# A state space scan over steps of four tokens, formed and read by matrix products, in a decoder kernel on eight cores

## The chip, the cores and the metric

The kernel runs on the eight cores of one Trainium2 chip, four on each of its two dies. Every core runs the same program on its own window of tokens and writes 32 of the 256 output rows. The metric is the device time in microseconds of the slowest core; lower is better. A core has TensorE (PE; its weight loads are shown apart as PEld), VectorE (DVE), ScalarE (ACT), GpSimd (POOL) and SyncE (SP), which issues most transfers; all transfers of a core go over its 16 DMA engines.

## The reference, cut to what matters

The model has two layers. Layer 0 is a diagonal complex state space mixer followed by a product-key expert mixer, layer 1 a windowed attention followed by another expert mixer. The change touches the condition vectors and the mixer of layer 0:

```python
cond = silu(c) @ w_cond + b_cond                      # 16 vectors of 1024; the first two modulate layer 0's norm
h = rmsnorm(x) * (1 + scale) + shift
u = h @ w_in                                          # 64 groups of 16 channels
# lb: 64 complex states a group, bb/c: complex input and output matrices
bu = einsum('gpc,sgc->sgp', bb, u)
x_s = lb * x_(s-1) + bu_s                             # associative scan over 256 tokens
y = real(einsum('gcp,sgp->sgc', c, x)) + d * u
y = gelu(y); y = y * sigmoid(y @ w_glu + b_glu); out = y @ w_out
```

## The kernel before, in words

Everything is f32, with features on the 128 partitions and the core's window of T = 256 tokens on the free axis; only its last 160 (`KEYS_N`) are needed behind the scan. Each engine has a hand-written order, tied to the others by semaphores. An f32 matrix product is two records on PE, each with a weight load and a matmul.

**Condition vectors.** `w_cond` is read as 128 blocks of 512 KB, one for each column of 128 values. The first 12 (`PE_COLS`) go over PE (`first_column`, L1431): the block is the weight, one column of silu(c) moves. Four more of the first 16, and all others, go over VectorE (`cond_column`, L902), one multiply-and-sum of 128x1024 each. After the first 20, 39 "early" columns (`EARLY_COLS`) are loaded by SP between the weight blocks, as many behind each block as `EARLY_WITH` (L95) says, into places that the scan or VectorE sets free; the rest follow during the experts.

**Tables.** For each of 32 pairs of groups (`PAIRS`; a pair's 128 complex states fill the partitions) the kernel makes cosine and sine of state angle times token, 32 x 256 each: GpSimd multiplies (L593), ScalarE scales (`turns`, L710) and takes sines (`trig`, L716), VectorE reduces the angles (L999 on). GpSimd forms the scaled input matrices, PE turns them (L1453).

**Scan.** `u` comes from PE (`w_in_part`, L1457), and ScalarE copies it out. For each pair PE forms the 128 states' inputs for 256 tokens (`bu_of`, L1476), ScalarE copies them (L767), VectorE (`m1_of`, L1039) and GpSimd (`m2_of`, L615) multiply by cosine and sine, VectorE combines (L1073, L1074), scans the real and the imaginary part over 256 tokens (L1086, L1087, a real scan with the decay), and VectorE (`p1_of`, L1049) and GpSimd (L633) turn the result back for 160 tokens. PE reads it with four products (L1508 to L1511); four pairs make one chunk of 128 channels, to which VectorE adds d * u (`y_of`, L1051). VectorE's order is `s5_round` (L1063), one pair after another.

**Behind the scan.** `w_glu`, `w_out` and the query weights `peer_wq` come in eight blocks each through a ring of four places (`load_block`, L486: block n waits for the product of block n - 4); PE's products are `product` (L1410). VectorE gates, adds the residual and forms early columns in between (`GLU_COLS`, `OUT_COLS`, `QUERY_COLS`). Then comes the first routing (`route(0)`), and GpSimd starts to gather expert rows. SP works through its list in order, so a wait ahead of one load holds all later ones.

## Time and profile before

| | us |
|---|---|
| median of three runs (1134.98 to 1139.75) | 1139.37 |
| the profiled execution | 1140.21 |
| its span on the slowest core (the eight: 1074.1 to 1138.2) | 1138.2 |
| busy: VectorE 66% | 746.8 |
| busy: PE 56% | 636.4 |
| busy: GpSimd 51% | 578.2 |
| moved from HBM, 269 GB/s on average | 306 MB |

The span is cut at points of the order of work: the first two vectors stand at 69 us, the scan's pairs run from 86 to 236 us, gate and output products follow to 282, the queries to 319, and from 331 on come the gathers of expert rows, which fill the rest with attention in between. Busy shares of the whole span mix these stages; each is read by itself.

### The profile page before, as it was taken

Reading aid. Unit: us, or ns where it says so; the run is one execution under the profiler, and the core shown is the slowest. Engines: PE = TensorE matmul, PEld = TensorE weight load, DVE = VectorE, ACT = ScalarE, POOL = GpSimd, SP = SyncE. Lnnn points to the kernel's source line nnn. Section 1 sums busy time; section 2 is a strip of 40 time slices with the busy share of each in tenths; the row PEclk is TensorE's granted clock in tenths of the full one; section 3 lists DMA queues with packets and bytes.
Section 4 is the critical chain, followed back from the end, with each engine's and each line's share of the span. In section 5 each row is a group of like instructions: output and inputs, shape, how many; then the busy total and the mean of one; then the engine's idle time right before and its main releaser. Section 6 shows DMA issues by size and latency. Waiting matters only on the chain.

```text
span 1138.2 us, 8288 instructions; the slowest of 8 cores (1074.1 to 1138.2 us)
## 1 busy us (share of the span) xinstructions
PE 636.4 (56%) x2434; PEld 319.8 (28%) x2434; DVE 746.8 (66%) x1519; ACT 148.6 (13%) x250; POOL 578.2 (51%) x470
## 2 busy tenths in 40 slices
PE   5968788698831197047604670096402965720287
PEld 5945445388720032011202120021100212320012
DVE  8989999975767742884285818680177506777911
ACT  6742111111120010010001000000000001120000
POOL 5404555400028876865687628874377600028871
PEclk9567979678765587569856975599955997555599
DMA  8463322159999999999999988899999996879995
GB/s 262 166 189 125 111 75 93 56 175 321 317 326 325 328 326 332 324 331 327 319 329 313 321 253 293 266 329 327 331 329 317 311 336 222 273 280 300 314 288 192
DMA packets 85292, 305.91 MB, mean 269 GB/s; under 512 B 10496, under 2 KB 11264, under 8 KB 84864
## 3 DMA queue, kind: packets, MB, share of 16 engines
q0 software_dynamic: 55296, 200.30, 54.0%
q1 hardware_dynamic: 28368, 102.17, 26.8%
q10 hardware_dynamic: 1584, 2.92, 1.0%
q8 instruction: 19, 0.31, 0.1%
q14 instruction: 25, 0.20, 0.1%
HBM read 306.27 MB, written 0.13 MB: 269 GB/s over the span
## 4 chain that ended last, share of the span: by engine, by line
DMA 31%; PE 20%; DVE 15%; issue 13%; POOL 6%; ACT 1%; DVEq 0%; POOLq 0%
DMA big<-u_tab,big 19%; DMA big<-v_tab,big 9%; PE bank L1571 9%; POOL big L650 5%; PE bank L1416 4%; DVE wz L1074 2%; PE bank L1637 1%; PE bank L1615 1%; DVE p L1049 1%; PE bank L1651 1%; DMA ring<-peer_wq 1%; DVE zz L1087 1%; DVE pT_before L1183 1%; DVE m L1042 1%; DMA cond_late<-w_cond 1%
## 5 line engine op out<-in xcount | busy, mean ns | idle before, releaser
L1571 PE MATMUL bank<-big 128*32 128x512 f32 x768 | 282.9, 654 | 378.2 <-DVE big L1193 334.0
L650 POOL DMA_INDIRECT big<-u_tab,big x192 | 246.0, 1281 | 326.2 <-issue 148.2
L650 POOL DMA_INDIRECT big<-v_tab,big x192 | 228.6, 1190 | 80.3 <-issue 49.9
L1183 DVE SCALAR_TENSOR_TENSOR big<-big 128x1024 bf16<-128x1024 f32 x96 | 117.5, 1224 | 174.7 <-DMA big<-u_tab,big 174.1
L1571 PEld LDWEIGHTS bank<-big 128*32 128x32 f32 x768 | 65.6, 115 | 581.9 <-DVE big L1193 335.0
L1183 DVE SCALAR_TENSOR_TENSOR pT_before<-big 128x1024 bf16<-128x1024 f32 x96 | 117.6, 1225 | 36.1 <-DMA big<-u_tab,big 35.5
L1416 PE MATMUL bank<-big,ring 128*128 128x160 f32 x384 | 68.5, 347 | 8.6 <-ACT big L697 6.0
L1416 PEld LDWEIGHTS bank<-big,ring 128*128 128x128 f32 x384 | 65.2, 227 | 12.9 <-issue 9.1
L633 POOL TENSOR_TENSOR p<-zz,big 128x320 f32<-128x320 f32 x32 | 30.2, 942 | 73.9 <-DVE zz L1087 73.9
L620 POOL TENSOR_TENSOR m<-bu,big 128x512 f32<-128x512 f32 x32 | 46.1, 1441 | 36.4 <-ACT bu L767 36.4
L904 DVE SCALAR_TENSOR_TENSOR big<-big,c_row 128x1024 f32<-128x1024 f32 x42 | 50.5, 1219 | 13.6 <-DMA big<-w_cond 13.5
L1466 PE MATMUL bank<-big,ring 128*128 128x256 f32 x128 | 42.6, 471 | 7.4 <-DVE big L1033 7.4
L1201 DVE COPY big<-bank 128x512 f32<-128x512 f32 x3 | 2.1, 691 | 67.7 <-PE bank L1571 66.9
L1436 PE MATMUL bank<-c_col,big 128*128 128x1 f32 x192 | 38.9, 340 | 13.2 <-DMA big<-w_cond 13.2
L904 DVE SCALAR_TENSOR_TENSOR cond_late<-cond_late,c_row 128x1024 f32<-128x1024 f32 x34 | 40.2, 1220 | 5.3 <-DMA cond_late<-w_cond 5.1
L1436 PEld LDWEIGHTS bank<-c_col,big 128*128 128x128 f32 x192 | 38.9, 316 | 13.2 <-issue 13.1
L1485 PE MATMUL bank<-big 32*128 32x256 f32 x128 | 41.2, 456 | 1.6 <-ACT big L703 1.6
L810 ACT ACTIVATE act_gelu<-big 128x32 f32<-128x32 f32 x6 | 1.4, 229 | 307.2 <-DVE pT_before L1183 307.2
L1049 DVE TENSOR_TENSOR p<-zz,big 128x320 f32<-128x320 f32 x32 | 39.9, 1248 | 0.0
L904 DVE SCALAR_TENSOR_TENSOR cring<-cring,c_row 128x1024 f32<-128x1024 f32 x30 | 35.7, 1224 | 5.0 <-DMA cring<-w_cond 5.0
L818 ACT COPY big<-bank 128x512 f32<-128x512 f32 x11 | 6.0, 588 | 251.3 <-PE bank L1571 244.6
L1074 DVE TENSOR_TENSOR wz<-m 128x256 f32<-128x256 f32 x32 | 36.6, 1145 | 0.0
(244 smaller groups left out, 887.3 us busy)
## 6 DMA issues: line engine op xcount, KB each, us to landing
big<-w_cond SPq DMA_DIRECT2D x54, 512.0 KB, 7.3
cond_late<-w_cond SPq DMA_DIRECT2D x34, 512.0 KB, 11.5
cring<-w_cond SPq DMA_DIRECT2D x30, 512.0 KB, 10.9
ring<-w_in SPq DMA_DIRECT2D x8, 512.0 KB, 7.9
ring<-w_glu SPq DMA_DIRECT2D x8, 512.0 KB, 3.6
ring<-w_out SPq DMA_DIRECT2D x8, 512.0 KB, 7.1
ring<-peer_wq SPq DMA_DIRECT2D x8, 512.0 KB, 12.1
big<-peer_wq SPq DMA_DIRECT2D x8, 512.0 KB, 16.3
```

The lines of the kernel that those rows point to most:

```text
L620: nc.gpsimd.tensor_tensor(m2[:, k], bu[:, k], bc(sinT, pr), ALU.mult).then_inc(s_m2, 1)
L633: nc.gpsimd.tensor_tensor(p2[:, q % 2, :, 0:KEYS_N], zz[:, q % 2, :, SEE], bc(sinT, pr, SEE), ALU.mult)\
L650: nc.gpsimd.indirect_dma_start(gathered[:, n % GATHERS], None, (U_TAB if table == "u" else V_TAB)[g // SEEN], bass.IndirectOffsetOnAxis(id ...
L904: v.scalar_tensor_tensor(blk, blk, 1.0, c_row[:], ALU.mult, ALU.mult, accum_out=cond[:, col:col + 1])\
L1049: v.tensor_tensor(p1[:, k, :, 0:KEYS_N], zz[:, k, :, SEE], bc(cosT, pr, SEE), ALU.mult).then_inc(s_p1, 1)
L1074: v.tensor_tensor(wz[:, k, 1], m1[:, k, 1], m2[:, k, 0], ALU.subtract).then_inc(s_wz, 1)
L1183: v.scalar_tensor_tensor(dump[count % 2], gathered[:, k], 1.0, h_tok[:, g % 2], ALU.mult, ALU.mult, accum_out=act_sum[:, g % 2, s:s + 1]). ...
L1416: last = mm(bank[m % 2][:, 0:KEYS_N], ring[:, (AT[name] + m) % 4, kc], src[:, kc], start=kc == 0, stop=kc == KC - 1)
L1436: last = mm(bank[7][:, i:i + 1], cond0[k][:, kc * P:kc * P + P], c_col[:, kc:kc + 1], start=kc == 0, stop=kc == KC - 1)
L1466: last = mm(bank[m % 2][:, 0:T], ring[:, m % 4, kc], hT[:, kc], start=kc == 0, stop=kc == KC - 1)
L1485: last = mm(bank[2 + q][:, i * T:i * T + T], bbt[rows, ch, i], uT[rows, ch], start=True, stop=True)
L1571: done = mm(bank[SUM_BANKS[half]][part, :], spread[:, g % 2, s], gathered[:, k, half * 512:half * 512 + 512], start=s < QUAD, stop=s >= EX ...
```

## The change

The scan no longer goes over 256 tokens but over 64 steps of four (`STEP`, `STEPS_N`). With the powers of a state's factor up to the fourth, three sets of matrices are formed on the chip: `into_state` (what each of a step's four tokens adds to the state at its end), `c_wide` (how the output at each of four places reads the state before the step) and `direct` (how tokens of a step act on each other, with d on its diagonal). For each chunk of four pairs:

- PE forms the steps' inputs (`pulses`: 32 products of 32 rows by 64 columns).
- VectorE (`s5_round(ch)`) turns 128x512 by the angles, scans 128x256 with four times the decay, the decay zero at each pair's first step, and turns back only the 40 steps that are read.
- PE reads the steps (`outputs`: 32 products with 128 rows and 40 columns and 40 with 32 rows, 72 in all); ScalarE's gelu takes them straight from PSUM.

GpSimd has no part in it any more beyond zeroing; ScalarE spreads C into `c_wide` (`c_out`) and writes the decay (`decay_of`). The angle tables are 32 x 64. The tables for B and C come unpadded, half as large. For the first two condition vectors `w_cond` is read as 16 blocks of 128 rows by 1024 columns that move through PE while silu(c), padded to 32 columns, is the weight (`first_block`); the two rows are copied out and turned into columns by small products (`first_vector`). Between them PE turns the four sets of input matrices (`into_turns`). Now 16 columns come first and 43 early ones follow, with other places and another `EARLY_WITH`.

```diff
-PE_COLS = 12
-FIRST_COLS = 20
-EARLY_COLS = 39
+PE_COLS = 16
+FIRST_COLS = 16
+EARLY_COLS = 43
...
-EARLY_WITH = [0] * 7 + [5, 2, 2, 2, 5] + [0] * 5 + [1] * 10 + [2] * 4 + [0]
-GLU_COLS, OUT_COLS, QUERY_COLS = (1, 1, 1, 1, 1, 1, 1, 1), (2, 1, 1, 1, 1, 1, 1, 1), (1, 2, 2, 2, 2, 2, 1, 1)
-BEFORE_GLU, BEFORE_QUERY = 6, 3
+EARLY_WITH = [0] * 8 + [2, 0, 0, 5, 6, 2, 2, 2, 2, 2, 2] + [1] * 13
+GLU_COLS, OUT_COLS, QUERY_COLS = (1, 1, 1, 1, 2, 2, 1, 1), (1, 1, 1, 1, 1, 1, 1, 1), (1, 2, 1, 2, 1, 1, 1, 1)
+BEFORE_GLU, BEFORE_QUERY = 12, 3
...
+        early_place = [(cring[:, k], None) for k in range(OWN_COLS)] + [(scan_cols[:, k], None) for k in range(2)] + \
+            [(area(at, D), (s_direct, 1)) for at in (12288, 13312)] + \
+            [(gathered[:, k], (s_pulse, KC)) for k in range(5)] + [(gathered[:, k], (s_y, KC)) for k in range(5, 9)] + \
+            [(gathered[:, k], (s_cdone, 7)) for k in range(9, 11)]
...
+            act.wait_ge(s_zero, 4)
+            for g in range(2):
+                rows = slice(64 * g, 64 * g + 64)
+                nc.scalar.copy(c_wide[rows, 0, 0, :, 16 * g:16 * g + 16], c_in[rows, 0]).then_inc(s_cwide, 1)
+                nc.scalar.mul(c_wide[rows, 0, 1, :, 16 * g:16 * g + 16], c_in[rows, 1], -1.0).then_inc(s_cwide, 1)
+            act.wait_ge(s_powers, 1)
+            decay_of(0)
+            decay_of(1)
+            evacuate(0)
+            c_out(1)
+            evacuate(1)
+            evacuate(2)
+            c_out(2)
+            evacuate(3)
+            c_out(3)
+            evacuate(4)
+            c_out(4)
+            evacuate(5)
...
+            for i in range(STEP):
+                j = STEP - 1 - i
+                if i >= 2:
+                    dve.wait_ge(s_into, 4 * (i - 1))
+                for c in range(2):
+                    st.add(v.tensor_tensor(part[0][:, c], b_in[:, c], e_re[:, j].unsqueeze(2).broadcast_to(wide), ALU.mult))
+                    st.add(v.tensor_tensor(part[1][:, c], b_in[:, 1 - c], b_cross[:, j, c].unsqueeze(2).broadcast_to(wide),
+                                           ALU.mult))
+                st.sync()
+                for g in range(2):
+                    rows = slice(64 * g, 64 * g + 64)
+                    v.tensor_tensor(b_wide[i % 2][rows, :, :, 16 * g:16 * g + 16], part[0][rows], part[1][rows], ALU.add)\
+                        .then_inc(s_bwide, 1)
...
+            dve.wait_ge(s_trig, 2)
+            dve.wait_ge(s_cwide, 4 + 2 * STEP)
+            def s5_round(ch):
+                pairs = slice(4 * ch, 4 * ch + 4)
+                dve.wait_ge(s_pulse, ch + 1)
+                pulse = inner[:, :, 0:2 * STEPS_N].rearrange("p q (c k) -> p q c k", c=2)
+                in_all = [P, 4, 2, STEPS_N]
+                st.add(v.tensor_tensor(by_cos, pulse, cosT[:, pairs].unsqueeze(2).broadcast_to(in_all), ALU.mult))
+                v.tensor_tensor(by_sin, pulse, sinT[:, pairs].unsqueeze(2).broadcast_to(in_all), ALU.mult).then_inc(s_rot, 1)
+                st.sync()
...
+                st.add(v.tensor_tensor_scan(state[:, 0], by, turned[:, 0], 0.0, ALU.mult, ALU.add))
+                v.tensor_tensor_scan(state[:, 1], by, turned[:, 1], 0.0, ALU.mult, ALU.add).then_inc(s_scan, 1)
...
+            def pulses(ch):
+                pe.wait_ge(s_evac, ch + 1)
+                if ch:
+                    pe.wait_ge(s_rot, ch)
+                for c in range(2):
+                    for i in range(STEP):
+                        for q in range(4):
+                            rows = slice(32 * q, 32 * q + 32)
+                            last = mm(bank[2 + q][:, c * STEPS_N:c * STEPS_N + STEPS_N], into_state[rows, i, ch, c],
+                                      uT[rows, ch, i], start=i == 0, stop=i == STEP - 1)
+                last.then_inc(s_pulse, 1)
...
+            def outputs(ch):
+                pe.wait_ge(s_state, 2 * ch + 2)
...
+                for s in range(STEP):
+                    cols = slice(s * OUT_N, s * OUT_N + OUT_N)
+                    for c in range(2):
+                        for q in range(4):
+                            mm(out[32 * q:32 * q + 32, cols], c_wide[:, s + 1, c, 4 * ch + q], seen_state[ch % 2][:, c, q],
+                               start=c == 0, stop=False)
+                    for i in range(s + 1):
+                        for q in range(4):
+                            rows = slice(32 * q, 32 * q + 32)
+                            last = mm(out[rows, cols], direct[rows, ch, s - i], uT[rows, ch, i, FIRST_OUT:STEPS_N],
+                                      start=False, stop=i == s)
+                last.then_inc(s_y, 1)
...
+            for i in range(4):
+                first_block(i)
             for ch in range(KC):
                 sum_squares(0, ch)
+            for i in range(4, 8):
+                first_block(i)
+            into_turns(0)
+            for i in range(8, 11):
+                first_block(i)
+            into_turns(1)
+            first_vector(0)
...
+            w_in_product(0)
+            w_in_product(1)
+            pulses(0)
+            for m in range(2, 6):
+                w_in_product(m)
+            direct_kernels()
+            pulses(1)
+            w_in_product(6)
+            outputs(0)
+            pulses(2)
+            w_in_product(7)
+            outputs(1)
+            for ch in range(3, KC):
+                pulses(ch)
+                outputs(ch - 1)
+            outputs(KC - 1)
```

## Rows read from the trace of the kernel before

**Rows 1.** Stretches: us; busy us (instructions) of PE, PEld, DVE, ACT, POOL; clock; DMA share; GB/s.

```profile
0.00:69.23 69.23, 49.05 (x224) 46.10 (x224) 64.39 (x115) 48.68 (x66) 28.53 (x22) 0.75 0.69 213
...
69.23:86.16 16.93, 12.66 (x42) 9.34 (x42) 11.50 (x26) 4.21 (x5) 1.59 (x2) 0.70 0.60 180
...
86.16:235.93 149.77, 120.06 (x473) 72.08 (x473) 146.60 (x201) 24.64 (x46) 73.51 (x63) 0.80 0.28 93
...
235.93:258.00 22.07, 21.59 (x135) 21.31 (x135) 18.16 (x36) 4.77 (x10) 0.00 (x0) 0.84 0.69 201
...
258.00:282.00 24.00, 23.20 (x140) 22.68 (x139) 13.42 (x28) 4.18 (x10) 0.00 (x0) 0.81 1.00 322
...
282.00:319.30 37.30, 29.48 (x144) 24.57 (x143) 23.13 (x45) 5.30 (x18) 0.00 (x0) 0.73 1.00 323
```

**Rows 2.** Groups of VectorE in the scan: count, busy us, mean ns, idle time before.

```profile
L1049 DVE TENSOR_TENSOR p<-zz,big 128x320 f32<-128x320 f32 x32 | 39.9, 1248 | 0.0
...
L1074 DVE TENSOR_TENSOR wz<-m 128x256 f32<-128x256 f32 x32 | 36.6, 1145 | 0.0
...
L1042 DVE TENSOR_TENSOR m<-bu,big 128x512 f32<-128x512 f32 x32 | 22.8, 711 | 0.0
...
L1086 DVE TENSOR_TENSOR_SCAN zz<-sm,wz 128x256 f32<-128x256 f32 x32 | 21.7, 677 | 0.0
...
L1073 DVE TENSOR_TENSOR wz<-m 128x256 f32<-128x256 f32 x32 | 17.0, 533 | 0.0
...
L1054 DVE SCALAR_TENSOR_TENSOR big<-big,dcol,bank 128x160 f32<-128x160 f32 x7 | 2.4, 348 | 0.0
```

**Rows 3.** DMA issues behind the scan (count, KB, us), then the timeline of PE there.

```profile
big<-w_cond SPq DMA_DIRECT2D x19, 512.0 KB, 9.8
...
235.93 20.63 PE L1416 MATMUL bank<-big,ring 128*128 128x160 f32 x128
...
314.86 4.20 PE L1416 MATMUL bank<-big,ring 128*128 128x160 f32 x16 [1.78 <-DMA ring<-peer_wq]
```

**Rows 4.** Timeline to 90 us: start, length, engine, line, operation, tiles, shape, count.

```profile
8.88 1.47 ACTq L677 DMA_DIRECT2D big<-s_b  x2
...
29.43 28.49 PE L1436 MATMUL bank<-c_col,big 128*128 128x1 f32 x144
...
34.85 1.91 POOL L602 TENSOR_TENSOR big<-big,sm 128x1024 f32<-128x1024 f32 x1 [13.21 <-DMA bglu<-b_glu]
...
62.67 3.42 PE L1453 MATMUL bank<-ident,big 128*128 128x128 f32 x12 [3.79 <-ACT big L752]
...
69.23 0.17 DVE L1025 TENSOR_TENSOR cond<-bank,bcond 128x12 f32<-128x12 f32 x1
...
80.27 0.37 ACT L703 COPY big<-bank 128x256 f32<-128x256 f32 x1 [8.33 <-PE bank L1466]
```

**Rows 5.** Groups of ScalarE to 90 us: count, busy us, mean ns, idle.

```profile
L713 ACT ACTIVATE big<-tt,eps_sb,sm 128x256 f32<-128x256 f32 x32 | 16.1, 588 | 5.3 <-issue 5.3
...
L742 ACT ACTIVATE big<-big 128x1024 f32<-128x1024 f32 x1 | 1.0, 1048 | 0.0
```

**Rows 6.** Timeline of PE's small products and weight loads (PEld), from several stretches.

```profile
84.00 1.13 PE L1485 MATMUL bank<-big 32*128 32x256 f32 x4
...
86.12 1.14 PE L1485 MATMUL bank<-big 32*128 32x256 f32 x8
...
322.74 0.71 PEld L1533 LDWEIGHTS bank<-big 128*32 128x32 f32 x16
...
765.16 0.57 PEld L1581 LDWEIGHTS bank<-ident,big 32*128 32x128 f32 x8 [0.84 <-issue]
...
970.00 0.47 PE L1716 MATMUL bank<-big,vN 32*64 32x64 f32 x2
...
970.40 0.47 PE L1715 MATMUL bank<-pT_before,vN 128*64 128x64 f32 x2
...
1129.55 1.86 PEld L1588 LDWEIGHTS bank<-big 128*128 128x128 f32 x16 [1.75 <-DVE big L1201]
```

More of the change, by code:

```diff
@@ new lines, in _ @@
+            act.wait_ge(s_powers, 1)
[11 more added lines that the diff above has]
+            evacuate(5)
+            act.wait_ge(s_direct, 1)
+            for half in range(2):
+                nc.scalar.copy(direct[:, 4 * half:4 * half + 4].rearrange("p a b c -> p (a b c)"), bank[6 + half][:, :])\
+                    .then_inc(s_directev, 1)
@@ L1100, in gated @@
+            dve.wait_ge(s_small, 32)
+            for ch in range(KC):
+                s5_round(ch)
+                if ch == 0:
+                    dve.wait_ge(s_directev, 2)
+                    for k in range(KC):
+                        v.scalar_tensor_tensor(direct[:, k, 0], select, dcol[:, k:k + 1], direct[:, k, 0], ALU.mult, ALU.add)\
+                            .then_inc(s_direct_d, 1)
             def gated(m):
@@ new lines, in _, with first_block @@
+            pe.wait_ge(s_silu, 1)
+            def first_block(i):
+                n, kc = i // KC, i % KC
+                pe.wait_ge(s_c0[i % len(cond0)], 16 * (i // len(cond0) + 1))
+                for half in range(2):
+                    at = 32 * (kc % 2 + 2 * half)
+                    last = mm(bank[4 + n][at:at + 32, :], c_pad[:, kc], cond0[i % len(cond0)][:, half * 512:half * 512 + 512],
+                              start=kc < 2, stop=kc >= KC - 2)
+                last.then_inc(s_cpe, 1)
@@ L1464, in w_in_part, with w_in_product @@
+            into_turns(2)
+            for i in range(13, 16):
+                first_block(i)
+            into_turns(3)
+            first_vector(1)
+            def w_in_product(m):
+                arrived("w_in", m)
+                if m >= 2:
+                    pe.wait_ge(s_evac, m - 1)
+                for kc in range(KC):
                     if m == 0:
                         pe.wait_ge(s_h, kc + 1)
-                    last = mm(bank[m % 2][:, 0:T], ring[:, m % 4, kc], hT[:, kc], start=kc == 0,
-                              stop=kc == KC - 1)
@@ new lines, in direct_kernels @@
+            def direct_kernels():
+                pe.wait_ge(s_cwide, 4 + 2 * STEP)
+                for ch in range(KC):
+                    at = (ch % 4) * P
+                    for c in range(2):
+                        for q in range(4):
+                            rows = slice(32 * q, 32 * q + 32)
+                            last = mm(bank[6 + ch // 4][rows, at:at + P], b_wide[1][:, c, 4 * ch + q],
+                                      c_wide[:, 0:STEP, c, 4 * ch + q], start=c == 0, stop=c == 1)
+                last.then_inc(s_direct, 1)
```

618 lines of the change are left out of this document (274 added, 344 removed).

## The prediction, made before the result was known

> **What bounds the kernel now.** The profiled execution took 1140.2 us (its span 1138.2), 0.8 over the median 1139.4; all sums are made against 1140.2. I read first the busy times by stage [rows 1]. The reader is to see three things there. Up to 69 us the first two condition vectors are formed; the scan runs from 86.2 to 235.9 us, with VectorE busy 146.6 of 149.8 us and the DMA engines at 0.28; from 258 us on the DMA share is 1.00. The second view groups VectorE in the scan [rows 2]: 32 pairs take 4.68 us each, and every round is its own chain of multiplies, adds and two scans. L1073 and L1074 have the same shape but 533 and 1145 ns, because GpSimd works beside them. So VectorE bounds the scan alone. The third view is what comes behind it [rows 3]: 19 of the 39 early condition columns still have to be loaded after the scan, PE's first 128 product records take 20.63 us, and the last `peer_wq` block is waited for at 314.86. Behind that point (the experts, nearly all DMA) no line changes, so whatever is gained or lost before the first routing shifts the rest.
>
> Call S the end of the scan (235.9 before). Then time = 1140.2 + (S - 235.9) + the change in the stretch from S to the first scores (83.4 us before, [rows 1]).
>
> **The change part by part: up to the two vectors.** Before, they stand at 69.23 [rows 4]. Removed are 192 weight loads with one moving column (144 of them 28.49 us), the angle work of 32 x 256 and GpSimd's tables. Added are 16 blocks of two 512-column products in separate column groups, but between them stand four rounds of transposes of the new input matrices, so that PE waits for VectorE and ScalarE. Tables: four loads of 512 KB issued at 8.88 were all in at 34.85 (GpSimd's wait), 26 us; now two, so some 28 (bounds 22 and 35). First matrix set: four multiplies of 512 at 0.71 and two adds of 1024 columns at some 1.2 (512 columns take 0.71, [rows 2]) = 5.2, at 33. Sixteen transposes at 0.27 (12 took 3.42) = 4. ScalarE then has 32 small activations, 0.3 each against 0.59 for four times the columns [rows 5] = 10, before it may empty the next set. After that: emptying and the first vector 5, two blocks 3.5, transposes 4, three blocks 5, transposes 4, last vector 3. Sum 33 + 4 + 10 + 24.5 = 71 at half clock; with the product part at full clock some 60. I take 66, bounds 57 and 73: a gain of 3. VectorE's four sets (21 us) and the angle work (8) lie beside it.
>
> **From the vectors to the first rotation.** Before, 69.23 to 86.16. The first product is emptied at 80.27, 11 us after the vectors; that stays. Then the order on PE is one product of `w_in`, the first pulses, three more; a product has 16 records of 256 columns, 4.1 by L1416's 20.63/128 per 160 columns [rows 3]. ScalarE's queue puts the last spreading of C (`c_out(4)`) behind `evacuate(4)`, and VectorE waits for it ahead of its first round; queued behind that wait is the whole scan. So 11 + 4.1 + 2.8 + 12.3 + 2.5 (two copies of 1024 at 1.05 and one of 256, [rows 5]) = 33, first rotation at 99, against 86. VectorE's forming of C, 4 x 4 us, is hidden in it; with that cover gone it would cost nothing more, since it ends at 66 + 7 + 16 = 89.
>
> **The scan.** VectorE per chunk of four pairs: two each of 512 columns at 0.71, 256 at 0.45, the scans at 0.67, 320 at 0.51 and 160 at 0.35 = 5.4 us ([rows 2]: L1042, L1086 and L1054; 0.45 and 0.51 lie on the line between L1054's 160 and L1042's 512 columns, since L1073 and L1049 have GpSimd beside them), eight times 43 instead of 147. GpSimd leaves the scan. PE gets what they lose. A pulse step is 32 matrix products, an output step 72, the direct kernels 64 once; each product is two records, so 64, 144 and 128 pairs of load and matmul. Counted from the first rotation, what PE does before the end is 128 (direct) + 7 x 64 + 8 x 144 = 1728 pairs, two `w_in` products (8.2), 1.5 for the direct kernels' way over ScalarE and VectorE, and 4 for drains.
>
> The price p of a pair is the term that decides, and the trace of before shows no long stream of such small pairs. Nearest rows [rows 6]: row groups do run side by side (L1485: 4 records in 1.13 us, and 8 on two row groups in 1.14). Sixteen loads on four column groups were issued in 0.71 us, 44 ns each. Eight transposes with 128-column weights went at 71 ns each, sixteen 128-column loads with 32 columns moving at 116 ns. From below: arrays alone. Sixteen records of 128-column weights per row group at 0.116, and 36 of 40 columns at 0.040 per column group (1.0 ns a column by L1416), with ten switches of the tile shape at 0.1, are 4.3 us a chunk, and twice that at half clock; the switches show in L1715 and L1716, two shapes of 64 columns that alternate every 0.40 us where two records need 0.13 at L1416's rate and 0.22 at half the clock. From above 0.116: nothing in it runs side by side. I take 0.044, since that row has small weights on four column groups, as the output steps have. Then an output step is 6.3, a pulse step 2.8, together 9.1 a chunk, above VectorE's 5.4, which is hidden.
>
> S = 99 + 1.5 + 8.2 + 4 + 1728 x 0.044 (76) = 188.7, or 112.7 + 1728 p. Against 235.9 that is -47.2.
>
> **Behind the scan.** Columns: 43 early ones instead of 39, of which 5 + 2 + 5 are issued before S, so 31 remain where 19 did [rows 3]: 12 blocks of 0.524 MB, 6.3 MB, at 322 GB/s 19.5 us. Cover: the 22 us after S moved 201 GB/s, so 22 x (322 - 201)/322 = 8.3 us of transfer were free. SP issues in order: `w_glu` 4 stands behind five columns that wait for the last pulse and behind the first `w_glu` product, a further 2. Following the blocks in issue order at 1.62 us each gives the same, first scores at S + 97: **+13**. VectorE's 43 columns (1.2 each) fit beside. No queue behind this is moved; GpSimd's first gather waits for routing as before.
>
> Sum: 1140.2 - 47.2 + 13 = **1106**.
>
> **The rivals.**
>
> *Slower: PE's issue bounds the scan.* If a pair costs more than 0.0638 us (S = 222.9), PE eats what VectorE gives. At 0.116, the row of L1588, S = 313 and the time 1230; with the 0.071 of L1581, S = 235 and 1153. For it: 832 + 64 products of 40 to 128 columns, a form that the trace never shows in length. Against it: both rows load 128 columns, four times what an output step's pair loads, so they can be the arrays' time and not the issue's.
>
> *Same: issue takes back just what VectorE gave.* Between the rows of 44 and 71 ns lies the tie: from 0.060 to 0.0666 a pair, S is 216 to 228 and the time within half a per cent of 1139.4. It is the same mechanism, a sequencer that feeds PE more slowly than its arrays work, at a middle price. The Trainium skill, "TensorE: Matmul & The Clock Gate", Back-to-back issue gap, gives two figures for matmuls with few columns: they don't start closer than 25 ns, or, with the hardware decoder off, the sequencer's 62 ns for each bind. By the second, an estimate of 1137 (62 ns a pair); by the first, the next rival. The loads 44 ns apart in the trace are under 62, but a burst of 32 instructions may have stood in the queue, so no run here settles it yet.
>
> *Faster still: the arrays or VectorE bound.* First rotation 99, one round 5.4, 6 for the direct kernels, seven rounds of 5.6, last outputs 3: S = 153, time 1070. At half clock (8.6 a chunk) it lies in the main case. For it speaks that row and column groups run side by side [rows 6]; against it, that nothing there ran longer than a burst, and that the granted clock in the scan was 0.80 on average [rows 1].
>
> *The gain is given back to the DMA.* With eleven places for columns, SP stops until VectorE has used one; if the columns' waits leave the queue idle as they did for 22 us before, the stretch grows by another 8 to 20: 1114 to 1126. For it stand the 201 GB/s there; against it, the share of 1.00 from 258 us on, with the same order of blocks [rows 1].
>
> **How the numbers follow.** Main case (1085 to 1125) 0.38, arrays or VectorE 0.22, DMA 0.10, the tie 0.08, dearer 0.22. Faster by over 0.5% (below 1133.7) 0.70, same 0.08, slower 0.22; half a per cent is about what a measurement of this kernel can tell from none. The main case's own range is 1085 to 1125. For 8 in 10 I leave out the fastest end of the arrays' case and the upper half of the dear one: 1065 to 1180.
>
> **What would show it.** Right: VectorE under 45 us in the scan, its rounds waiting for PE; a chunk at 8 to 10 us; first rotation near 99; the stretch from the scan's end to the scores near 97 us with a DMA share near 1.0. Wrong: chunks over 12 us with PE's loads further apart than 64 ns and no other engine late (issue), chunks near 5.5 with VectorE full, or the vectors later than 75 us because transposes and blocks wait on each other.

## The result and the profile after

The changed kernel takes 1080.34 us (median of four, 1077.15 to 1083.4) against 1139.38: a ratio of 0.9481, 95% interval 0.9436 to 0.9526. The forecast was 1106: the direction was right, but the gain is 59 us where 33 were forecast. The profiled execution took 1077.78 us, its slowest core 1075.9.

| | before | forecast | after |
|---|---|---|---|
| first two vectors stand | 69.2 | 66 | 63.6 |
| first rotation on VectorE | 86.2 | 99 | 93.3 |
| scan's end S (first `w_glu` product) | 235.9 | 188.7 | 158.4 |
| from S to the first scores | 83.4 | 97 | 101.0 |
| first scores | 319.3 | 285.7 | 259.4 |

First come the stretches of the kernel after (us; busy us of PE, PEld, DVE, ACT, POOL; granted clock; DMA share; GB/s); they answer to [rows 1].

```profile
0.00:63.64 63.64, 32.70 (x160) 19.10 (x160) 44.16 (x92) 36.62 (x95) 13.82 (x17) 0.84 0.78 256
63.64:93.33 29.69, 25.48 (x159) 21.90 (x160) 21.56 (x38) 20.81 (x24) 0.00 (x0) 0.83 0.29 86
93.33:122.54 29.21, 25.40 (x791) 21.65 (x789) 20.26 (x48) 6.54 (x13) 0.00 (x0) 0.98 0.33 97
122.54:158.40 35.86, 33.03 (x972) 28.72 (x972) 24.52 (x50) 2.28 (x6) 0.00 (x0) 0.50 0.24 77
158.40:201.00 42.60, 29.44 (x167) 28.17 (x162) 24.16 (x48) 5.22 (x11) 0.00 (x0) 0.77 0.88 291
201.00:223.50 22.50, 19.07 (x110) 17.81 (x109) 9.90 (x20) 3.85 (x9) 0.00 (x0) 0.81 0.99 323
223.50:259.30 35.80, 29.71 (x146) 24.09 (x146) 19.95 (x39) 6.21 (x18) 0.00 (x0) 0.75 0.95 316
```

The scan went from 149.8 to 65.1 us, and its bound from VectorE to PE: in the second half PE is busy 33.0 of 35.9 us, at a clock of 0.50, the lower of its two levels. VectorE's groups in the scan (count, busy us and mean ns, idle time before) answer to [rows 2]:

```profile
L1094 DVE TENSOR_TENSOR_SCAN wz<-decay,wz 128x256 f32<-128x256 f32 x8 | 5.5, 691 | 2.9 <-ACT decay L699 2.6
L1084 DVE TENSOR_TENSOR prod<-inner,big 128x512 f32<-128x512 f32 x8 | 5.5, 690 | 18.5 <-PE inner L1520 15.2 <-ACT big L693 3.2
...
L1100 DVE TENSOR_TENSOR out_mem<-wz,big 128x320 f32<-128x320 f32 x8 | 3.9, 493 | 0.8
...
L1089 DVE TENSOR_TENSOR wz<-prod 128x256 f32<-128x256 f32 x8 | 3.4, 426 | 0.8
...
L1106 DVE TENSOR_TENSOR out_mem<-out_mem 128x160 f32<-128x160 f32 x8 | 2.6, 325 | 0.3
```

With their twins the ten groups sum to 41.3 us where 43 were forecast, and before six of its eight rounds VectorE waits for PE's pulses (15.2 us in all). The timeline of the kernel after (start, length, engine, line, what, count, idle time before and its releaser):

```profile
31.54 0.69 DVE L1033 TENSOR_TENSOR prod<-wz,sm 128x512 f32<-128x512 f32 x1 [12.65 <-issue]
...
63.64 0.17 DVE L1052 TENSOR_TENSOR cond<-upper,bcond 128x16 f32<-128x16 f32 x1 [2.10 <-PE upper L1465]
...
93.33 0.69 DVE L1084 TENSOR_TENSOR prod<-inner,big 128x512 f32<-128x512 f32 x1 [3.24 <-ACT big L693]
...
97.38 2.01 PE L1520 MATMUL inner<-big 32*128 32x64 f32 x64
99.33 3.72 PE L1508 MATMUL lower<-big,ring 128*128 128x256 f32 x16
102.98 0.35 PE L1548 MATMUL upper<-out_mem,big 128*32 128x40 f32 x16
103.26 0.27 PE L1553 MATMUL upper<-big 32*32 32x40 f32 x8
...
104.93 0.49 PE L1553 MATMUL upper<-big 32*32 32x40 f32 x32
105.35 1.78 PE L1520 MATMUL inner<-big 32*128 32x64 f32 x54
108.96 0.65 PE L1520 MATMUL inner<-big 32*128 32x64 f32 x10 [1.83 <-issue]
...
118.70 0.26 PE L1553 MATMUL upper<-big 32*32 32x40 f32 x4 [0.66 <-issue]
...
122.55 3.68 PE L1520 MATMUL inner<-big 32*128 32x64 f32 x60 [1.33 <-issue]
...
129.80 3.69 PE L1520 MATMUL inner<-big 32*128 32x64 f32 x64
133.43 0.49 PE L1548 MATMUL upper<-out_mem,big 128*32 128x40 f32 x16
133.85 0.36 PE L1553 MATMUL upper<-big 32*32 32x40 f32 x8
...
136.39 0.76 PE L1553 MATMUL upper<-big 32*32 32x40 f32 x32
137.08 3.69 PE L1520 MATMUL inner<-big 32*128 32x64 f32 x64
...
144.35 3.69 PE L1520 MATMUL inner<-big 32*128 32x64 f32 x64
...
148.10 2.35 SPq L503 DMA_DIRECT2D big<-w_cond  x5
...
156.44 0.36 PE L1548 MATMUL upper<-out_mem,big 128*32 128x40 f32 x8 [1.30 <-issue]
...
162.83 0.33 SPq L493 DMA_DIRECT2D ring<-w_glu  x1
...
178.76 4.47 PE L1435 MATMUL lower<-big,ring 128*128 128x160 f32 x16 [6.99 <-DMA ring<-w_glu]
```

What to read: a pair is one weight load and its matmul. An output step of 144 pairs lasts 2.37 us at the full clock (102.98 to 105.35, 16.5 ns a pair) and 3.65 at half (133.43 to 137.08, 25 ns). A pulse step of 64 pairs lasts 1.95 (97.38 to 99.33) and 3.63 (129.80 to 133.43), 30 and 57 ns a pair. From 129.8 to 151.6 a chunk takes 7.27 us (137.08 to 144.35) and is these two steps without a pause.

The rows also show what an output step is made of. It changes eight times between 128-row and 32-row weights. From start to start, a series of 16 pairs of one shape takes 0.28 us at full clock (102.98 to 103.26) and a series of 32 takes 0.42 (104.93 to 105.35); at half clock they take 0.42 and 0.69. So 16 more pairs cost 0.14 and 0.27 us, 9 and 17 ns each, and every series has some 0.14 us beside that at either clock. The first part nearly doubles with the slower clock and the second does not.

### The profile page after: what moved, and what is told of

It reads as the page before. It is cut to its first block, busy times and chain, and to the rows that moved or that the text cites. A ratio compares the mean times of both kernels' runs of the same rounds, so it can differ in the third digit from the quotient of the medians.

```text
span 1075.9 us, 10598 instructions; the slowest of 8 cores (992.4 to 1075.9 us)
## 1 busy us (share of the span) xinstructions
PE 569.0 (53%) x3778; PEld 283.4 (26%) x3778; DVE 635.0 (59%) x1404; ACT 137.5 (13%) x271; POOL 485.7 (45%) x401
## 4 chain that ended last, share of the span: by engine, by line
DMA 36%; PE 26%; issue 16%; DVE 12%; POOL 7%; ACT 2%; ACTq 0%; POOLq 0%; SPq 0%; DVEq 0%
DMA big<-u_tab,big 18%; DMA big<-v_tab,big 12%; POOL big L613 7%; PE upper L1633 7%; PE lower L1435 4%; PE lower L1508 3%; PE inner L1520 2%; DMA ring<-w_glu 2%; PE lower L1677 2%; PE inner L1699 2%; DMA ring<-w_out 1%; PE upper L1553 1%; PE upper L1548 1%; DMA cond_late<-w_cond 1%; DVE pT_before L1202 1%
## 5 line engine op out<-in xcount | busy, mean ns | idle before, releaser
L1633 PE MATMUL upper<-big 128*32 128x512 f32 x768 | 278.3, 644 | 379.7 <-DVE big L1212 331.2
L1633 PEld LDWEIGHTS upper<-big 128*32 128x32 f32 x768 | 64.4, 115 | 579.8 <-DVE big L1212 332.1
L1435 PE MATMUL lower<-big,ring 128*128 128x160 f32 x384 | 71.1, 353 | 22.2 <-DMA ring<-w_glu 9.4
L1435 PEld LDWEIGHTS lower<-big,ring 128*128 128x128 f32 x384 | 66.3, 231 | 27.8 <-issue 19.2
L1508 PE MATMUL lower<-big,ring 128*128 128x256 f32 x128 | 31.5, 409 | 4.3 <-DVE big L1059 4.3
L1508 PEld LDWEIGHTS lower<-big,ring 128*128 128x128 f32 x128 | 26.0, 206 | 8.5 <-issue 4.4
L1520 PE MATMUL inner<-big 32*128 32x64 f32 x512 | 23.7, 346 | 3.2 <-issue 3.2
L1617 PE MATMUL inner<-ident,big 128*128 128x128 f32 x96 | 15.9, 333 | 16.9 <-ACT big L775 16.9
L1520 PEld LDWEIGHTS inner<-big 32*128 32x128 f32 x512 | 22.1, 255 | 4.4 <-issue 4.0
L1650 PE MATMUL inner<-big 128*128 128x32 f32 x128 | 16.7, 286 | 10.1 <-ACT big L801 4.7
L1650 PEld LDWEIGHTS inner<-big 128*128 128x128 f32 x128 | 15.8, 201 | 17.5 <-ACT big L801 8.4
```

What stands on the lines that cost most here:

```text
L1435: last = mm(bank[m % 2][:, 0:KEYS_N], ring[:, (AT[name] + m) % 4, kc], src[:, kc], start=kc == 0, stop=kc == KC - 1)
L1508: last = mm(bank[m % 2][:, 0:T], ring[:, m % 4, kc], h0[:, kc], start=kc == 0, stop=kc == KC - 1)
L1520: last = mm(bank[2 + q][:, c * STEPS_N:c * STEPS_N + STEPS_N], into_state[rows, i, ch, c], uT[rows, ch, i], start=i == 0, stop=i == STEP - 1)
L1617: last = mm(bank[TOK_BANKS[ch // 4]][:, (ch % 4) * P:(ch % 4) * P + P], sq_part[:, ch], ident[:], start=True, stop=True)
L1633: done = mm(bank[SUM_BANKS[half]][part, :], spread[:, g % 2, s], gathered[:, k, half * 512:half * 512 + 512], start=s < QUAD, stop=s >= EX ...
L1650: last = mm(dst[:, ch * OWN:ch * OWN + OWN], src[:, ch * P:ch * P + P], select, start=True, stop=True)
```

## The experiments

All times are medians. The kernels ran in groups, each beside the kernel before, so that the ratios compare them more safely than the times. The stages are those of the slowest core of each profiled execution. The cores of one execution differ (S in the kernel after lies between 157.4 and 161.0 us, 159.0 in the mean of the eight), so that small shifts of a stage are given as means over the eight cores too.

| kernel | us | ratio to before (95%) | vectors | first rotation | S | first scores |
|---|---|---|---|---|---|---|
| after | 1080.34 | 0.9481 (0.9436 to 0.9526) | 63.6 | 93.3 | 158.4 | 259.4 |
| outs_serial | 1160.7 | 1.0213 (1.0163 to 1.0263) | 64.7 | 93.2 | 237.3 | 336.4 |
| pulses_twice | 1102.17 | 0.9693 (0.9664 to 0.9723) | 63.6 | 95.1 | 188.0 | 285.7 |
| wide4 | 1078.67 | 0.948 (0.9434 to 0.9526) | 63.3 | 91.5 | 158.4 | 258.1 |
| old_vectors | 1093.72 | 0.9603 (0.957 to 0.9636) | 83.5 | 114.5 | 184.2 | 283.3 |
| turns | 1075.1 | 0.9445 (0.9393 to 0.9498) | 62.1 | 90.6 | 159.4 | 258.4 |
| early_issue | 1070.44 | 0.9392 (0.936 to 0.9424) | 54.3 | 83.8 | 150.7 | 247.9 |
| places | 1074.39 | 0.9449 (0.9394 to 0.9504) | 62.8 | 92.2 | 164.3 | 260.6 |
| cols_late | 1081.95 | 0.9492 (0.9452 to 0.9532) | 64.4 | 94.2 | 161.0 | 263.6 |
| early_turns | 1066.55 | 0.9395 (0.9364 to 0.9427) | 53.4 | 82.0 | 150.1 | 249.4 |
| spread | 1083.18 | 0.952 (0.9483 to 0.9556) | 64.4 | 88.6 | 166.2 | 265.9 |
| all_three | 1067.81 | 0.9392 (0.9362 to 0.9423) | 53.3 | 77.5 | 154.8 | 250.7 |
| wide_late | 1065.43 | 0.9384 (0.9354 to 0.9415) | 52.0 | 81.7 | 142.9 | 243.4 |

### What a pair costs: the same pairs in another order

```diff
                 for s in range(STEP):
-                    for c in range(2):
-                        for q in range(4):
...
-                    for i in range(s + 1):
-                        for q in range(4):
-                            rows = slice(32 * q, 32 * q + 32)
...
+                    for q in range(4):
+                        rows = slice(32 * q, 32 * q + 32)
+                        for c in range(2):
...
+                        for i in range(s + 1):
```

> The changed kernel with the 18 products of one column group of an output step issued one after the other, group by group, where four groups took turns: the same 144 pairs, the same shapes, nothing side by side any more. Theory A (a pair's price is array time, and the 17 ns at full clock and 25 ns at half clock come from four column groups that work side by side): an output step goes from 2.45 to some 5 to 10 us at full clock and from 3.6 to 7 to 14 us at half clock; the scan ends 25 to 80 us later, time 1105 to 1160. Theory B (the price is that of issuing a pair, whatever the order, as the 0.044 us of the prediction had it): an output step stays within 0.5 us of 2.45 and 3.6, the time within 4 us of 1080.

PE's timeline of this kernel at half clock, one chunk:

```profile
152.97 3.69 PE L1520 MATMUL inner<-big 32*128 32x64 f32 x64
156.60 0.47 PE L1549 MATMUL upper<-out_mem,big 128*32 128x40 f32 x4
157.00 0.34 PE L1552 MATMUL upper<-big 32*32 32x40 f32 x2
...
169.90 0.74 PE L1552 MATMUL upper<-big 32*32 32x40 f32 x8
170.57 3.69 PE L1520 MATMUL inner<-big 32*128 32x64 f32 x64
```

The pulses are unchanged; the output step takes 13.97 us (156.60 to 170.57) instead of 3.65, 3.8 times as long, 97 ns a pair. Nothing but the order is different, so no fixed price of issuing a pair, 25 ns or 44, describes it. The order does two things. Four pairs of one column group take 0.40 us (156.60 to 157.00) and eight take 0.67 (169.90 to 170.57), so that a further pair costs 67 ns where it costs 17 when four groups take turns: four column groups work side by side when their turns alternate. And the shape of the weights now changes 32 times in a step and not 8, at some 0.13 us a series; so of the 13.97 us some 9.6 are pairs and 4.3 are changes of shape, an estimate from these rows. S comes 78.9 us later and the kernel is slower than before. The slower rival of the prediction lies in this order.

### Does PE set the chunk?

```diff
-                for c in range(2):
+                for c in (0, 0, 1, 1):
                     for i in range(STEP):
                         for q in range(4):
```

> The changed kernel with every pulse chain formed twice into the same place: 64 more pairs in each of the eight chunks, VectorE's round untouched. Theory A (PE's arrays bound every chunk from 122 us on, 7.27 us = 3.69 + 3.6): a chunk there takes 10.9 us, the scan ends 5 x 3.7 + up to 3 x 2 later, time 1098 to 1106. Rival (VectorE's round of 5.4 us and the semaphores between the engines set the 7.27, and PE has room): under a third of that, time below 1088.

S is 29.6 us later, 27.8 of them behind the first rotation (22.2 and 20.2 in the mean of the eight cores), and the time 21.8 us longer. Theory A holds: the added pulse steps lengthen the chunks (pulses of 128 records take 7.1 us) and are not hidden behind VectorE.

### The clock

```diff
+            def wide(n):
+
+                for k in range(n):
+                    mm(bank[0][:, 0:T], ident[:], xT[:, k], start=True, stop=True)
+
+            pe.wait_ge(s_evac, KC)
             for ch in range(3, KC):
                 pulses(ch)
+                wide(4)
                 outputs(ch - 1)
```

> The changed kernel with four products that fill the whole array (128x128 weights, 256 columns moving, 8 records) put between the pulses and the outputs of chunks 3 to 7; their result is not used. They cost 1.75 us a chunk at the full clock's 0.22 us a record, 3.5 at half. Theory A (the half clock from 122 us on comes with the small tiles, since 0.98 was granted while products of w_in still ran among them): the granted clock in the scan's second half stays above 0.9, pulses take 2.0 and outputs 2.5 us, a chunk 6.3 to 6.8 instead of 7.27, the scan ends 2 to 5 us earlier, time 1074 to 1079. Rival (the clock falls whatever the shape): pulses 3.7, outputs 3.6, a chunk 10.8, the scan ends 17 us later, time 1095 to 1100.

```profile
137.31 2.01 PE L1520 MATMUL inner<-big 32*128 32x64 f32 x64
139.26 1.99 PE L1573 MATMUL lower<-xT,ident 128*128 128x256 f32 x8
...
143.67 2.01 PE L1520 MATMUL inner<-big 32*128 32x64 f32 x64
...
155.45 0.49 PE L1548 MATMUL upper<-out_mem,big 128*32 128x40 f32 x16 [4.04 <-issue]
```

More work made the chunk shorter: 6.36 us (137.31 to 143.67) against 7.27, at a granted clock of 0.87 from 122.5 us to the scan's end, against 0.50. So the half clock came with the small tiles: it went when full-array products stood among them. Yet S is the same, 158.4 (157.6 against 159.0 in the mean of the eight cores): a pause of 4.04 us, for which the trace names no releaser, stands in the last output step, where the kernel after has 1.30. The time is not to be told from that of after.

### The vector part undone

```diff
-                for half in range(2):
...
+                for kc in range(KC):
+                    last = mm(bank[7][:, i:i + 1], cond0[i % len(cond0)][:, kc * P:kc * P + P], c_pad[:, kc, 0:1],
+                              start=kc == 0, stop=kc == KC - 1)
```

> The changed kernel with the vector part undone alone: the first 16 condition columns are formed with the weights as the stationary side and one moving column (128 products), in the same 16 places of PE's order; the row copies of ScalarE and the eight products with the halves go. Theory A (PE's order sets the vectors): 256 records at 0.198 us are 51 us where 13.7 us of blocks stood, PE has 15 us of room between 30 and 62, so the vectors stand at 80 to 88 instead of 63.6 and the time is 1095 to 1105. Theory B (the 32 + 32 small activations and the transposes on ScalarE set them, as the sum of the prediction had it, with the vector part worth 3 us): vectors at 62 to 68, time within 5 us of 1080.

```profile
49.39 10.24 PE L1453 MATMUL upper<-c_pad,big 128*128 128x1 f32 x48
59.49 1.95 PE L1472 MATMUL lower<-ident,big 128*128 128x128 f32 x8
...
83.45 0.17 DVE L1050 TENSOR_TENSOR cond<-upper,bcond 128x16 f32<-128x16 f32 x1 [5.29 <-PE upper L1453]
```

Theory A: up to 213 ns a record (48 in 10.24 us), and every round of transposes waits its turn behind them. The vectors come 19.8 us later and the median time is 13.4 us longer (the profiled execution, 1105.2, was the longest of the four). How much later they come depends on the clock: on this core the granted clock was 0.50 while these 48 records ran, on core 6 of the same execution it was 0.74, the 48 took 7.14 us and the vectors stood at 70.4, 7.5 later than on that core of the kernel after. The prediction's gain of 3 us for the vectors was against before. There they stood at 69 without four sets of transposes between; that the part buys room on PE for these is the likely reading, and no run takes the transposes away.

### What stands before the vectors

```diff
-            for pr in range(PAIRS):
-                nc.scalar.activation(rest_turns[:, pr], tt[:], ACT.Copy, scale=sm[:, 76, pr:pr + 1])\
-                    .then_inc(s_turns, 1)
...
+            st.add(v.tensor_tensor(rest_turns, tt[:].unsqueeze(1).broadcast_to([P, PAIRS, STEPS_N]),
+                                   rl4.unsqueeze(2).broadcast_to([P, PAIRS, STEPS_N]), ALU.mult))
```

> The changed kernel with ScalarE's second 32 small activations (7.75 us ahead of its second emptying) replaced by one multiply of 128x2048 on VectorE, placed at 18.9 us where VectorE is idle until 31.5. Theory A (as the prediction's sum had it, ScalarE's small activations stand on the path to the vectors): the emptying of the second set starts 7.7 us earlier, the vectors come 4 to 7 us before 63.6, the first rotation and the scan's end move with them; time 1073 to 1077. Rival (the blocks' DMA or VectorE's matrix sets are late next): vectors within 1.5 us of 63.6, time within 2 of 1080.

The result lies between the two: the vectors come 1.6 us earlier, the first rotation 2.7, S not at all (a pause of 3.21 us in the last output step). The interval overlaps that of after.

```diff
+            for dst, src in ((bcond[:], b_cond), (norm_sb[:], norms), (ident[:], ident_d)):
+                act.dma_start(dst, src).then_inc(s_const, 16)
+            for dst, src in ((b_in, s5_b), (c_in, s5_c), (dcol[:], s5_d), (bglu[:], b_glu)):
+                act.dma_start(dst, src).then_inc(s_s5in, 16)
             act.dma_start(c_row[:], c_row_d).then_inc(s_crow, 16)
...
-            for dst, src in ((bcond[:], b_cond), (norm_sb[:], norms), (ident[:], ident_d)):
-                act.dma_start(dst, src).then_inc(s_const, 16)
-            for dst, src in ((b_in, s5_b), (c_in, s5_c), (dcol[:], s5_d), (bglu[:], b_glu)):
-                act.dma_start(dst, src).then_inc(s_s5in, 16)
```

> The changed kernel with ScalarE's seven small and large loads (the scan's tables among them) issued at 0.75 us, where they were issued from 11.55 on behind an activation that waits for VectorE. Theory A (what counts is the issue, as each takes some 12 to 15 us once issued): VectorE's first matrix set begins at 20 to 24 instead of 31.5, the vectors come 3 to 8 us earlier, time 1072 to 1078. Rival (the loads share the engines with 8.4 MB of condition columns, which are then later by what the tables are earlier, and PE's order waits for them): vectors within 2 us of 63.6, time within 3 of 1080.

In the kernel after the same load was issued at 13.25 us:

```profile
13.25 0.73 ACTq L639 DMA_DIRECT2D wz<-s_b  x1
```

With the early issue:

```profile
2.63 0.45 ACTq L624 DMA_DIRECT2D wz<-s_b  x1
...
18.96 0.69 DVE L1033 TENSOR_TENSOR prod<-wz,sm 128x512 f32<-128x512 f32 x1
...
54.26 0.17 DVE L1052 TENSOR_TENSOR cond<-upper,bcond 128x16 f32<-128x16 f32 x1 [3.31 <-PE upper L1465]
```

Theory A, and more than forecast: the first set begins 12.6 us earlier, the vectors come 9.4, S 7.7 and the first scores 11.5 us earlier; 1070.4 us. So the 12.65 us of idle VectorE ahead of 31.54 in the kernel after came from loads whose issue stood behind activations that wait for VectorE. In the trace of the kernel after, that wait holds an operation of VectorE on 128x32 (L945) that took 5.11 us from 3.62 on, where others of its kind take 0.18; GpSimd ran two memsets of 3.52 us each beside it. No run moves the memsets.

The two edits together:

> The early issue of ScalarE's loads and the multiply on VectorE in place of ScalarE's second 32 activations, both at once. Theory A (after the tables come early, VectorE's four matrix sets of 5 us and the rounds of transposes and copies are what stands before the vectors, about 30 us from the first set as with the multiply alone): first set at 24.6, vectors at 53 to 55, first rotation 82 to 84, scan's end 149 to 152, time 1067 to 1071, hardly better than the early issue alone. Rival (the 7.75 us of activations are a step of their own in that chain): vectors at 48 to 50, time 1062 to 1066.

Theory A, though the 24.6 named there belongs to the second set of the early issue (its first begins at 18.96, here at 21.16). The vectors stand at 53.4, S at 150.1; no better by the interval than the early issue alone.

### The stretch behind the scan

```diff
-EARLY_WITH = [0] * 8 + [2, 0, 0, 5, 6, 2, 2, 2, 2, 2, 2] + [1] * 13
+EARLY_WITH = [0] * 8 + [2, 0, 0, 7, 4, 2, 2, 2, 2, 2, 2] + [1] * 13
...
+            [(area(at, D), (s_plain, AT["w_in"] + KC)) for at in (16384, 17408)] + \
```

> The changed kernel with two more places for condition columns, in the memory of the normalised tokens, which is free once the last product of w_in is done (some 112 us); two columns less then have to be loaded behind the scan. Theory A (the stretch behind the scan is bound by its bytes, as the prediction's +13 assumed: 1.62 us a block): the scan's end stays at 158.4, the first scores come 2.5 to 4 us earlier, 255.5 to 257, time 1076 to 1078. Rival (the stretch is bound by waits of the queue, the rings or PE, and not by bytes): first scores within 1 us of 259.4, time within 2 of 1080.

```profile
123.45 0.34 PE L1554 MATMUL upper<-big 32*32 32x40 f32 x4 [4.61 <-issue]
```

From S to the first scores it takes 96.3 us, 4.7 less (95.1 against 99.8 in the mean of the eight cores), more than the 3.2 that two blocks at 1.62 would give. But S itself is 5.9 later: the pause that in the kernel after is 0.66 us at this very record is 4.61 here, with the two columns in flight; on the eight cores it is 0.4 to 1.0 and 3.0 to 5.3. Another 1.7 us is a product of `w_in` that took 5.41 us where it took 3.72. The first scores are 1.2 us later, and the interval overlaps that of after.

```diff
-            [(gathered[:, k], (s_pulse, KC)) for k in range(5)] + [(gathered[:, k], (s_y, KC)) for k in range(5, 9)] + \
+            [(gathered[:, k], (s_y, KC)) for k in range(5)] + [(gathered[:, k], (s_y, KC)) for k in range(5, 9)] + \
```

> The changed kernel with the five columns that wait for the last pulse made to wait for the last output, so that they are issued at some 157 instead of 148.1 us. Theory A (the stretch behind the scan is bound by its bytes, so that idle time of the DMA engines before its start is paid in full): 5 x 1.62 = 8.1 us less are covered, the first scores 6 to 9 us later, time 1086 to 1090. It also bears on the 1.30 us in which PE stood without a named releaser in its last output step: if the columns' transfers hold up PE's code, that gap is gone, otherwise it stays. Rival (waits, not bytes): time within 3 of 1080.

```profile
157.37 0.49 PE L1548 MATMUL upper<-out_mem,big 128*32 128x40 f32 x16 [1.53 <-DVE out_mem L1107]
...
161.01 1.44 PE L1435 MATMUL lower<-big,ring 128*128 128x160 f32 x4
```

The last output step has no pause (157.37 to 161.01, 3.64 us), and none on the other seven cores, where the kernel after has 1.0 to 2.9 us on all eight. So the pause there belongs to the columns' transfers. S is no earlier for it on this core, 161.0, since a product of `w_in` took 5.83 us here and not 3.72; in the mean of the eight cores it is 158.6 against 159.0. The price of the lost cover is smaller than bytes alone make it: S to the first scores is 102.6 us, 1.6 more (1.4 in the mean), where 6 to 9 were expected; the time can't be told from after's. That fits a stretch bound by bytes only from the issue of `w_glu` 4 on and by the queue's order before it; no run tried this by itself, so the size of either stays open.

### Orders that use this

Spread four products of `w_in` over the chunks, so that wide work stands among the small:

```diff
             evacuate(1)
+            c_out(2)
+            c_out(3)
             evacuate(2)
-            c_out(2)
+            c_out(4)
             evacuate(3)
-            c_out(3)
-            evacuate(4)
-            c_out(4)
-            evacuate(5)
...
-            evacuate(6)
-            evacuate(7)
+            evacuate(4)
             for ch in range(KC):
...
                 gelu_of(ch)
+                if ch + 5 < KC:
+                    evacuate(ch + 5)
...
-            for m in range(2, 6):
+            for m in range(2, 4):
                 w_in_product(m)
             direct_kernels()
...
-            for ch in range(3, KC):
+            for ch in range(1, KC):
                 pulses(ch)
+                if ch + 3 < KC:
+                    w_in_product(ch + 3)
+                else:
+                    pe.wait_ge(s_evac, KC)
+                    for k in range(2):
+                        mm(bank[0][:, 0:T], ident[:], xT[:, k], start=True, stop=True)
                 outputs(ch - 1)
```

> The changed kernel with the order in the scan changed: four of the products of w_in are put one into each chunk from the second on, where all but two stood ahead of the scan; two wide unused products stand in each of the last three chunks; ScalarE's spreading of C goes ahead of the emptying of the later products. PE's necessary work stays the same. Theory A (PE bounds everything from the first product to the scan's end, and its half clock in the second half is the price of having only small tiles left there): granted clock above 0.9 throughout, first rotation at 87 to 89 instead of 93.3, the scan's end at 146 to 151 instead of 158.4, first scores 6 to 11 us earlier, time 1068 to 1075. Rival (VectorE's round of 5.4 us with its way to PE and back is next at once): scan's end 155 to 158. Second rival (the gaps in which PE waits for nothing in the trace grow by as much, as in the run with four wide products): scan's end 155 to 158 too, but with gaps of over 8 us in sum.

The stretch from the first rotation to S:

```profile
88.62:166.20 77.58, 67.55 (x1805) 55.97 (x1803) 47.76 (x103) 9.94 (x21) 0.00 (x0) 0.81 0.26 79
```

It failed: S is 166.2. The clock was 0.81, two of the moved products took 5.3 and 6.1 us instead of 3.7, and the pauses of PE's matmuls without a releaser add up to 9.6 us, 5.1 in the kernel after. The first rotation came 4.7 us earlier, but behind it PE had four products of `w_in` to do, where the kernel after has two.

> Early issue, multiply on VectorE and the new order in the scan together. If the gains lie behind one another on the same path, the scan ends at 137 to 142 and the first scores come some 17 to 20 us before 259.4, time 1058 to 1063. If the stretch behind the scan takes part of it back (fewer bytes moved before the scan's end, the queue held by the same places), first scores at 246 to 250, time 1066 to 1070.

S at 154.8, 4.8 later than with the two edits at the front alone (early_turns); the time is the same within the intervals.

The last run takes the edits of early_turns, the wide products of wide4 and the later columns of cols_late:

> Early issue and multiply on VectorE (vectors at 53.4, scan's end at 150.05 so far), with the four wide unused products of chunks 3 to 7 and with the five columns behind the last pulse waiting for the last output. Theory (two separate costs stand in the scan's second half: the half clock, 0.9 us a chunk net of the wide products, and the stretch in the last output step in which PE waits for nothing in the trace while the columns are transferred, 1.3 to 4.0 us): chunks of 6.35 us, no such stretch in the last step, the scan's end at 143 to 147. Against after's own stretch the queue then has up to 8 us less cover, of which the run with late columns alone showed some 3 in the first scores: these at 245 to 249, time 1062 to 1067. Rival (that stretch is there without columns in flight, or the clock falls): the scan's end at 149 to 152, time 1067 to 1071.

```profile
140.44 0.35 PE L1548 MATMUL upper<-out_mem,big 128*32 128x40 f32 x16 [0.89 <-DVE out_mem L1107]
...
142.87 0.40 PE L1435 MATMUL lower<-big,ring 128*128 128x160 f32 x1
```

The last output step takes 2.43 us without a pause, the clock from 110 to 152 us is 0.99, S is 142.9 and the first scores 243.4, 16 us ahead of after. At 1065.43 us it has the lowest median of all, 1.0% below after by the ratios, with intervals that don't touch; from early_issue, early_turns (1066.55) and all_three the intervals don't tell it, though its first scores are 6 us earlier than in early_turns.

## Why the prediction was right in direction and wrong in size

**The bound.** Right: VectorE bound the scan before, GpSimd leaves it, VectorE's round costs 5.2 us where 5.4 were forecast, and PE becomes the bound, as pulses_twice shows.

**The price of a pair** was the step that failed: "The price p of a pair is the term that decides ... I take 0.044, since that row has small weights on four column groups". Measured, without pauses: direct kernels 3.6 us; pulse steps three times 1.95, once 4.0, three times 3.63; output steps three times 2.4 and five times 3.65. That is some 50 us for 1728 pairs, 29 ns each, where 76 were in the sum; these 26 us are the miss of the stretch behind the first rotation (65.1 against 89.7), and the other terms of that stretch were 1.4 short. The row taken, sixteen loads in 0.71 us [rows 6], was a short burst, and not of pairs like these: its matmuls move 256 columns each, where an output step's move 40.

```profile
322.74 1.28 PE L1533 MATMUL bank<-big 128*32 128x256 f32 x16
```

How much of the 44 ns came from that, no run separates. The prediction's lower bound, which summed the time of each row and column group and 0.1 us for a change of shape (4.3 us a chunk), was the right way to reckon, in its parts too: at full clock a chunk is 1.95 + 2.37 = 4.32 us, with 9 ns a pair and some 0.14 us a series of one shape in the output step. At half clock the bound gave 8.6, and 7.27 came, below the 8 to 10 that were named as the sign: a pulse step grew 1.86 times, an output step only 1.54 times, since the 0.14 us of a series did not grow. So what came is the cause of the rival "the arrays or VectorE bound" (the arrays) at a clock that the text had put into the main case. The measured time lies 5 us below the main case's own range.

**The slower rival** was a true mechanism with a wrong condition. It is not the number of pairs but their order that decides: with no turns among column groups a pair costs 97 ns at half clock, the changes of shape included, and the kernel is 2% slower than before.

**The tie.** Output steps start a matmul every 16.5 ns for 144 in a row, so the issue is not as slow as the tie needed. The Trainium skill's "TensorE: Matmul & The Clock Gate", Back-to-back issue gap, gives 25 ns as the least distance of two starts for so few columns and 62 ns with the hardware decoder off; this trace, with 16.5, disagrees with both for matmuls that alternate among column groups.

**The front.** Vectors at 63.6 for 66, inside the bounds, but by two errors that cancel: the first matrix set stood at 36.6 and not at 33, since the tables came at 31.54 for 28, and what follows took 27 us where the 66 left 33. The 3 us named as the gain are not the worth of the part, which undone alone costs 13. The first rotation was 5.7 us early: 2.4 from the vectors, the rest from products of `w_in` at 3.5 us for 4.1 and pulses at 2.0 for 2.8. The wait for ScalarE's last spreading of C ahead of it came as forecast (3.24 us at 93.33).

**Behind the scan.** +17.5 for +13. Bytes and the rate (323 GB/s) were right; the cover, what could be moved in idle time of the queue, was set too large. The five columns issued at 148.1 had landed before `w_glu` 4 could be issued at 162.83, behind the first product of `w_glu` (the DMA share was 0.03 from 157.5 to 163 us), and the sixth product then waited 6.99 us for its block. The "further 2" of the forecast for that wait was too little. The rival in which the queue gives back another 8 to 20 us had the right cause, at 4.5 us.

Sum by the prediction's own steps: 1140.2 - 77.5 + 17.5 = 1080.2, against 1077.8 measured in the profiled execution; the other 2.4 us lie behind the first scores and stay unexplained.

## What to carry to other kernels

Price a stream of small matrix products by the time that each row and column group of the array is occupied, at both clocks, and by the number of changes of shape. Write the loops so that neighbouring products go to different groups and products of one shape stand together. A row of a trace is a price only for products with as many moving columns. When a part makes room on an engine, price it against the kernel with the other parts in place, not against the kernel before. Look for issues that stand behind another engine's chain: moving seven DMA issues up gave about 10 us, the largest gain of a single edit here.

## What was not expected of the hardware

**PE pauses every so many records, and transfers lengthen the pauses.** In the scan PE pauses without a releaser. Between the pauses at 118.70 and at 122.55 lie 128 pairs, 256 instructions; in the scan the queue named "instruction" moves 14 packets, 0.23 MB, 16 KB each. Counted in PE's loads and matmuls, on all eight cores of the kernel after and of eleven of the twelve other kernels here, the pauses of over 0.3 us without a releaser between the first rotation and S stand multiples of 256 records apart, within one record, whatever product stands there; in outs_serial, at 97 ns a pair, there is none. The pause at 118.70 is 0.66 us in after and 4.61 with two columns in flight; in the last output step it is 0.76 to 4.69 us with five columns in flight and none where they start later. That transfers lengthen these pauses is shown by these two edits; that it is PE's code that comes late is the likely reading of the count and the queue, and how the transfers delay it is open. The Trainium skill, "Runtime: NRT & Kernel Launch", Instruction fetch mechanics, has blocks of 256 instructions, which agrees, and holds that their fetch is hidden behind the issue; if the pauses are that fetch, at 16.5 ns a pair it is not.

**A busy PE at half clock.** From 122.5 to 158.4 us PE was busy 92% of the time and was granted 0.50; with eight full-array records in each chunk it was granted 0.87 there, and 0.99 from 110 to 152 us in the last run, and a chunk with more work took 0.9 us less. With two such products in only the last three chunks, as in spread, 0.76 was granted from 140 us to S. In outs_serial PE was busy throughout from 122.5 us to S, and 0.53 was granted.
